# Fetching the experts' rows by an indexed transfer instead of by a selection matmul

## The diff under test

From the second pair on, the rows are fetched and not gathered by matmul. During the first two items VectorE adds the high and low rows of each tile of tokens into `x_rows`, and GpSimd stores them to `token_rows` in the chip's memory. In the second item of a pair TensorE multiplies `sel` with the row numbers (`row_num`, less 288, so that an empty slot gets row 288, a row of zeros), VectorE turns the sums into integers, and GpSimd starts two indirect transfers of 128 rows each into `x_rows`. TensorE then transposes them, 16 blocks of 128x128 a pair. The last half chunk of `down` now comes after those transposes, and the first half of the next item's `gate` 0 is moved ahead of the scatter. VectorE's selection stands at group 1 of the item and not at 3; its side steps are taken one at a time, not two, over two items. The first pair is gathered as before.

```diff
+       ("row_no", TT)]
...
+        row_num = nc.alloc_sbuf_tensor_at("row_num", [P, TT, 2], F32R, offset=num_at)
...
+        slot_row = sb("slot_row", [P, 2], U32)
+        x_rows = nc.alloc_sbuf_tensor_at("x_rows", [P, 2, D_MODEL], F32, offset=h_at)
+        token_rows = nc.dram_tensor("token_rows", [TT * P, D_MODEL], F32, kind="Internal").ap()
...
+            def number_rows(p):
+
+                pe.wait_ge(sel_ready, p + 1)
+                pe.wait_ge(row_num_set, 1)
+                for e in range(2):
+                    for t in range(TT):
+                        last = mm(bank[7][:, 300 + 2 * e:302 + 2 * e], sel[:, t, e * W:(e + 1) * W],
+                                  row_num[:, t, :], start=(t == 0), stop=(t == TT - 1))
+                last.then_inc(row_sums, 1)
+
+            def turn_pair(p, q):
+
+                pe.wait_ge(x_rows_in, 32 * p)
+                for k in range(2 * q, 2 * q + 2):
+                    for e in range(2):
+                        at = k % 2 * 2 * W + e * W
+                        last = nc.tensor.transpose(bank[2 + q % 2][:, at:at + W], x_rows[:, e, k * P:(k + 1) * P], ident)
+                last.then_inc(gathered, 1)
...
-                hidden("gate", 0)
+                hidden("gate", 0, (1,) if begun else (0, 1))
...
                     hidden("gate", g)
+                    if g == 3 and after == "pair":
+                        number_rows(x_next)
                     turn(g - 1)
...
                 if after == "pair":
-                    gather_pair(x_next, 0)
-                    gather_pair(x_next, 1)
+                    turn_pair(x_next, 0)
+                    turn_pair(x_next, 1)
                 if after == "one":
                     gather_one(i + 1, 0)
-                for half in range(2):
-                    down(E_GROUPS - 1, half)
+                down(E_GROUPS - 1, 0)
                 if after == "pair":
                     for q in (2, 3):
                         pe.wait_ge(x_lo_done, 4 * x_next + q - 1)
-                        gather_pair(x_next, q)
+                        turn_pair(x_next, q)
+                down(E_GROUPS - 1, 1)
+                if after == "pair":
+                    hidden("gate", 0, (0,), i + 1, 0, 4 * x_next)
...
+                dve.wait_ge(r_start, KB)
+                for t in range(2):
+                    V.tensor_tensor(x_rows[:, t, :], h_tok_hi[:, t, :].bitcast(F32), h_tok_lo[:, t, :].bitcast(F32),
+                                    ALU.add).then_inc(rows_staged, 1)
+                    yield
+                for _ in range(CPI - CUT_AHEAD - KB):
+                    yield
+                dve.wait_ge(rows_out, 32)
+                V.tensor_tensor(x_rows[:, 0, :], h_tok_hi[:, 2, :].bitcast(F32), h_tok_lo[:, 2, :].bitcast(F32),
+                                ALU.add).then_inc(rows_staged, 1)
+                yield
...
+                            if g == 1 and after == "pair":
+                                select(bass.ds(2 * x_next, 1), bass.ds(2 * x_next + 1, 1))
                             if g == 3 and after == "pair":
-                                select(bass.ds(2 * x_next, 1), bass.ds(2 * x_next + 1, 1))
+                                dve.wait_ge(row_sums, x_next)
+                                V.tensor_scalar(slot_row[:, :], bank[7][:, 300:304:2], float(TOKENS), None,
+                                                ALU.add).then_inc(slot_row_ready, 1)
...
-                        next(beside, None)
                         next(beside, None)
...
+                    for t in range(TT):
+                        pool.wait_ge(rows_staged, t + 1)
+                        G.dma_start(token_rows[t * P:(t + 1) * P, :], x_rows[:, t % 2, :]).then_inc(rows_out, 16)
+                    pool.wait_ge(rows_out, 16 * TT)
+                    for pair in range(1, PAIRS):
+                        pool.wait_ge(slot_row_ready, pair)
+                        for e in range(2):
+                            G.indirect_dma_start(
+                                out=x_rows[:, e, :], out_offset=None, in_=token_rows[:, :],
+                                in_offset=bass.IndirectOffsetOnAxis(slot_row[:, e:e + 1], 0)).then_inc(x_rows_in, 16)
```

More of the change, by code:

```diff
@@ L29 @@
 I32 = mybir.dt.int32
+U32 = mybir.dt.uint32
 P = 128
@@ L83 @@
 CST = [("ident", P), ("before", P), ("inv_count", MB * TOKENS), ("slot", W), ("rank8", N_EXPERTS),
-       ("valid", TT), ("upper", 1), ("extra_no", MAX_EXTRA), ("earlier", CAND * CAND), ("cand_expert", CAND)]
+       ("valid", TT), ("upper", 1), ("extra_no", MAX_EXTRA), ("earlier", CAND * CAND), ("cand_expert", CAND),
+       ("row_no", TT)]
 CST_ALL = sum(n for _, n in CST)
@@ L157, in build @@
         assert odd_at + 2 * 4 * GB * W <= nc.sbuf_base
+        num_at = (nc.sbuf_base + 4 * TT * W + 31) // 32 * 32
         bs = sb("bs", [P, DEPTH, MB, TOKENS])
+        assert num_at + 8 * TT <= nc.sbuf_base
+        row_num = nc.alloc_sbuf_tensor_at("row_num", [P, TT, 2], F32R, offset=num_at)
         pool_at = (nc.sbuf_base + 31) // 32 * 32
@@ L313, in build @@
         pad_ready, r_start = sem("pad_ready"), sem("r_start")
+        rows_staged, rows_out, row_sums = sem("rows_staged"), sem("rows_out"), sem("row_sums")
+        row_num_set = sem("row_num_set")
+        slot_row_ready, x_rows_in = sem("slot_row_ready"), sem("x_rows_in")
         route, exp_done, chosen_ready, pos_ready = (sem("route"), sem("exp_done"),
@@ L847, in _, with item, hidden @@
             pe.sem_inc(scattered, PAIRS * KB)
-            def item(i, e, x_from, n_scat, after, x_next=None):
-                def hidden(kind, g):
+            def item(i, e, x_from, n_scat, after, x_next=None, begun=False):
+                def hidden(kind, g, halves=(0, 1), i=i, e=e, x_from=x_from):
                     out = bank[2 * (g % 2) + (kind == "up")][:, 0:GC]
-                    for half in range(2):
+                    for half in halves:
                         p = item_place[kind, g, half]
@@ L943, in _ @@
             for j in range(PAIRS - 1):
-                item(2 * j, 0, 4 * j, j + PAIRS, "hold")
+                item(2 * j, 0, 4 * j, j + PAIRS, "hold", begun=j > 0)
                 item(2 * j + 1, 1, 4 * j, j + PAIRS, "pair", j + 1)
-            item(N_EXPERTS - 2, 0, 4 * (PAIRS - 1), N_EXPERTS - 1, "hold")
+            item(N_EXPERTS - 2, 0, 4 * (PAIRS - 1), N_EXPERTS - 1, "hold", begun=True)
             pe.wait_ge(table_ready, 1)
@@ L1839, in item @@
                     V.memset(scat[0][:, :].bitcast(F32), 0.0)
+            V.tensor_copy(row_num[:, :, :], const("row_no").unsqueeze(2).broadcast_to([P, TT, 2])).then_inc(row_num_set, 1)
             beside = extra_items()
             item(0, 0, PAIRS, "hold", beside=beside)
+            item(1, 1, PAIRS, "pair", 1, beside=beside)
             for _ in beside:
                 pass
-            item(1, 1, PAIRS, "pair", 1)
             with dve.Fori(1, PAIRS - 1) as j:
@@ L1974, in constants @@
     c["cand_expert"] = np.tile(np.arange(CAND) % N_EXPERTS, (P, 1))
+    c["row_no"] = np.arange(P)[:, None] + P * np.arange(TT)[None, :] - TOKENS
     return np.concatenate([c[n].reshape(P, size) for n, size in CST], axis=1).astype(np.float32)
```

## What the kernel has to compute

```python
def moe_swiglu(h, w_router, w_gate, w_up, w_down):
    logits = (h @ w_router).astype(jnp.float32)
    top_logit, top_e = lax.top_k(logits, TOP_K)
    gates = jax.nn.softmax(top_logit, axis=-1).astype(h.dtype)
...
    def expert_block(args):
        tok, e = args
        xb = h_pad[tok]
        return (jax.nn.silu(xb @ w_gate[e]) * (xb @ w_up[e])) @ w_down[e]
...
    return jnp.zeros((T, D), h.dtype).at[sorted_tok].add(y_assign * w_assign[:, None])
```

## The kernel as it stood

| | |
|---|---|
| time, median of 3 runs (lowest to highest) | 1541.32 us (1538.1 to 1541.64) |
| the profiled execution's own time / its span | 1540.11 / 1538.0 us |
| TensorE busy (share of the span) | 1512.8 us (98%) |
| VectorE busy | 1248.5 us (81%) |
| ScalarE busy | 967.7 us (63%) |
| GpSimd busy | 60.1 us (4%) |
| moved by DMA | 429.20 MB, mean 279 GB/s |
| granted TensorE clock, mean | 0.996 |

### Profiler output for the unedited kernel

How to read it: one execution, slowest core, us unless ns; L and a number is a source line. 1 busy time by engine, 2 the same in 40 slices (tenths; PEclk the granted TensorE clock), 3 DMA queues, 4 the chain that set the end, 5 groups by cost and what they waited for, 6 DMA issues and landing times.

```text
span 1538.0 us, 21257 instructions
## 1 busy us (share of the span) xinstructions
PE 1512.8 (98%) x8131; PEld 1311.5 (85%) x8131; DVE 1248.5 (81%) x1306; ACT 967.7 (63%) x904; POOL 60.1 (4%) x81
## 2 busy tenths in 40 slices
PE   9999999999998999999999999999999999999998
PEld 8969999999996778888888888888888888888886
DVE  7978555544797699999898898889899988899884
ACT  5645333344553667777777777777777776777773
POOL 3402000000020000000000000000000000000000
PEclk9999999999999999999999999999999999999999
DMA  9726544444242299999979999979999998999980
GB/s 341 153 85 202 182 161 162 162 164 169 82 140 83 104 353 379 369 363 372 369 286 375 378 359 365 377 288 356 379 365 370 380 351 301 370 369 369 371 327 31
DMA packets 65320, 429.20 MB, mean 279 GB/s; under 512 B 9168, under 2 KB 13200, under 8 KB 13776
## 3 DMA queue, kind: packets, MB, share of 16 engines
q1 hardware_dynamic: 60320, 424.67, 74.2%
q0 software_dynamic: 1984, 2.10, 0.9%
q10 hardware_dynamic: 2928, 1.18, 0.3%
HBM read 425.55 MB, written 2.37 MB: 278 GB/s over the span
## 4 chain that ended last, share of the span: by engine, by line
issue 66%; PE 27%; DVE 4%; ACT 1%; DMA 1%; POOL 0%; SPq 0%; ACTq 0%; DVEq 0%; POOLq 0%
PE bank L526 21%; PE bank L660 2%; DVE work L1456 1%; DMA ring<-in_w_e_gate 1%; PE bank L550 1%; PE bank L505 1%; DVE w_lo L1245 1%; ACT w_hi L994 0%; PE bank L488 0%; ACT h L1030 0%; PE bank L472 0%; PE bank L516 0%; DVE r L1312 0%; DMA h<-in_x_t 0%; DVE work L1361 0%
## 5 line engine op out<-in xcount | busy, mean ns | idle before, releaser
L1798 DVE TENSOR_TENSOR w_lo<-ring,w_hi 128x2048 fp32r<-128x2048 f32 x320 | 730.8, 2290 | 93.2 <-ACT w_hi L1181 92.5
L1181 ACT ACTIVATE w_hi<-ring 128x2048 fp32r<-128x2048 f32 x320 | 612.9, 1917 | 170.8 <-PE bank L833 170.8
L833 PE MATMUL bank<-w_hi,x_hi 128*128 128x512 f32 x896 | 354.9, 396 | 2.1 <-DVE w_lo L1798 1.7
L833 PE MATMUL bank<-w_hi,x_lo 128*128 128x512 f32 x896 | 349.4, 390 | 0.0
L833 PE MATMUL bank<-w_lo,x_hi 128*128 128x512 f32 x896 | 348.7, 389 | 0.0
L833 PEld LDWEIGHTS bank<-w_hi,x_hi 128*128 128x128 f32 x896 | 168.3, 188 | 38.0 <-issue 3.2
L526 PE MATMUL bank<-x_hi,w_hi 128*128 128x290 f32 x664 | 199.3, 300 | 0.6 <-DVE w_lo L1245 0.5
L833 PEld LDWEIGHTS bank<-w_hi,x_lo 128*128 128x128 f32 x896 | 168.2, 188 | 35.9
L526 PE MATMUL bank<-x_lo,w_hi 128*128 128x290 f32 x664 | 197.5, 297 | 0.0
L526 PE MATMUL bank<-x_hi,w_lo 128*128 128x290 f32 x664 | 197.0, 297 | 0.0
L833 PEld LDWEIGHTS bank<-w_lo,x_hi 128*128 128x128 f32 x896 | 168.5, 188 | 32.9
(11 more groups left out here) (264 smaller groups left out, 1854.7 us busy)
## 6 DMA issues: line engine op xcount, KB each, us to landing
ring<-in_w_e_gate SPq DMA_DIRECT2D x112, 1024.0 KB, 6.8
ring<-in_w_e_up SPq DMA_DIRECT2D x112, 1024.0 KB, 6.9
ring<-in_w_e_down SPq DMA_DIRECT2D x112, 1024.0 KB, 7.0
ring<-in_w_in SPq DMA_DIRECT2D x16, 1024.0 KB, 5.9
ring<-in_w_ff_gate SPq DMA_DIRECT2D x14, 1024.0 KB, 5.6
ring<-in_w_ff_up SPq DMA_DIRECT2D x14, 1024.0 KB, 4.9
ring<-in_w_ff_down SPq DMA_DIRECT2D x14, 1024.0 KB, 4.9
ring<-in_w_out SPq DMA_DIRECT2D x8, 1024.0 KB, 9.3
```

Of the source, the lines that this page charges most:

```text
L833: ins = mm(out, x, w[slot][:, columns], start=(first and n == 0), stop=(last and n == 2), skip_group_check=True)
L1181: A(w_hi[(CUT0 + p) % SPLIT][:, :], ring[(START + p) % SLOTS][:, :], ACT.Copy).then_inc(hi_done, 1)
L1798: V.tensor_tensor(w_lo[(CUT0 + p) % SPLIT][:, :], ring[(START + p) % SLOTS][:, :], w_hi[(CUT0 + p) % SPLIT][:, :].bitcast(F32), ALU.subtra ...
```

## Measured

Change in run time: -0.6%.

The changed kernel takes 1530.89 us (median of 4 runs, 1529.94 to 1531.5) against 1541.48 us for the kernel before in 4 runs (1538.1 to 1542.68). The ratio is 0.994, with a 95% interval of 0.9921 to 0.9959. That is 10.6 us less, and by the interval 6 to 12 us. The spans of the two profiled executions are 1538.0 and 1529.7 us.

The account below looks back on a forecast made before the run. The prediction took TensorE to bound the expert stage, its matmuls running without gaps: 11.4 us saved minus 3 us of new waiting, about 8.4 us off 1541.3, so 1533 us, with a range of 1526 to 1541 us.

Parts of the forecast that it names:

- 11.4 us off TensorE's work: Expert stage: 16 transposes and six short row-number matmuls replace 48 gathering matmuls, saving 3.8 us per pair, three times.
- 3 us of new waiting: At the pair boundaries, between scatter and next weights, TensorE waits for VectorE: 1 us per pair, 3 us in all.
- The price of the swap: On TensorE, per pair: 5.7 us of gather goes, 1.4 of transposes and 0.5 of row numbers come, leaving 3.8.
- the loss of the gather as a pause for VectorE: Pair boundary: VectorE used to catch up during the gather; one reason for the 1 us of new waiting per pair.
- the half chunk moved ahead of the scatter: Next item's first matmuls: only one chunk remains between scatter and next weights; other reason for 1 us waiting per pair.
- let the row additions hide behind the matmuls: VectorE's three row sums should hide behind TensorE's matmuls, as the ring holds several chunks; no time was charged.
- The transfers did hide: Staging of rows, 1.5 MB written and 3 MB read back, should hide behind the matmuls; no time was charged.
- the strongest way to the other side: Rival: with 3% to spare, 4.7 MB of row traffic stalls TensorE 13 us; with waiting, 1546 us; chance of slower 0.09.

## Afterwards

### Why the prediction was right, and where its steps missed

The prediction said 1533 us, as 11.4 us off TensorE's work less 3 us of new waiting. The kernel took 1530.89 us against 1541.48 us, and the direction, the main mechanism (fewer matmuls on the engine that sets the end) and the range held.

**Main cause: TensorE executes fewer matmuls, and it sets the end.** In the trace of the kernel before, two bursts of 24 gathering matmuls took 2.87 us each; in the changed one, two bursts of 8 transposes take 0.79 us each. With the gather put back into the changed kernel and all else kept, each of the three items that fetch a pair grew by 4.0 us, the stage by 11.9 us from the first item to the last, and the kernel took 1543.33 us, 1.001 of the kernel before (0.9996 to 1.0024). Nothing else of the change makes up for that.

**The price of the swap was 0.3 to 0.5 us a pair too good.** The prediction took 3.8 us a pair: 5.7 for the gather, less 1.4 for the transposes and 0.5 for the row numbers. Measured were 5.74, 1.58 and 0.65 us, thus 3.5 us by these rows; the gather put back gives 4.0 us less 0.65, thus 3.35. The 0.16 us between the two stand in the timelines as well: the first matmul behind a burst runs longer to the next one's start behind transposes (first two lines, after) than behind the gather (last two, before).

```profile
764.63 0.47 PE L863 MATMUL bank<-w_hi,ad_hi 128*128 128x512 f32 x1
764.94 0.39 PE L863 MATMUL bank<-w_lo,ad_hi 128*128 128x512 f32 x1
...
766.03 0.39 PE L833 MATMUL bank<-w_hi,ad_hi 128*128 128x512 f32 x1
766.26 0.40 PE L833 MATMUL bank<-w_lo,ad_hi 128*128 128x512 f32 x1
```

That is 0.31 us against 0.23 us, twice a pair. The transposes were priced nearly right because the prediction went by the distance between starts: their recorded duration is 272 ns each, but eight of them take 0.79 us, 99 ns each. The Trainium skill, TensorE: Matmul & The Clock Gate, Part 4: PE-mode transpose, gives about 275 ns for a transpose within a kernel, measured on a 128x128 block of bf16. The recorded duration of the fp32 blocks here, 272 ns, is close to that.

**The new waiting was half of the estimate.** The prediction put 1 us a pair on the sums, slot masks and cut that VectorE owes between the scatter and the next weights. That wait is in the trace of the changed kernel, in the place that was named, right behind the transposes of the slot gates:

```profile
780.80 0.55 PE L923 MATMUL bank<-cst,bs 128*128 128x128 f32 x3
781.72 0.50 PE L863 MATMUL bank<-w_hi,x_hi 128*128 128x512 f32 x1 [0.36 <-DVE w_lo L1847]
```

The next matmul starts 0.92 us after the first of the three transposes. In the kernel before:

```profile
784.10 0.55 PE L893 MATMUL bank<-cst,bs 128*128 128x128 f32 x3
784.58 0.50 PE L833 MATMUL bank<-w_hi,x_hi 128*128 128x512 f32 x1
```

There it is 0.48 us. The items right behind a scatter grew by 0.4, 0.7 and 0.4 us, 1.5 us in all and not 3. The prediction gave two reasons, the loss of the gather as a pause for VectorE and the half chunk moved ahead of the scatter. With the gather put back into the changed kernel the waits stayed, at 0.35, 0.67 and 0.36 us; with the half chunk put back behind the scatter they were gone. So it is the moved half chunk that makes them, and the gather does not take them away.

**What the moved half chunk is for was missed.** The prediction counted it only as a cause of waiting. With the half chunk put back behind the scatter the stage took 3.9 us more: TensorE waited 5.0 us, three times 1.7 us, for the low parts of the items' outputs. In the kernel before, 2.87 us of gathering stood between the last matmul of `down` and the scatter, and there was no such wait; the half chunk covers that time now. The 1.5 us of waiting that it causes are already taken off in these 3.9 us.

**The side steps were missed, and they did not all hide.** The side steps are small VectorE operations slipped in behind its cuts of the weights, the three row additions among them. The prediction gave the others no term and let the row additions hide behind the matmuls. In the kernel before, two side steps followed each cut in the first item. In the stretch from 540 to 560 us VectorE was busy for 19.66 of 20 us and TensorE for 18.69, and TensorE's longest wait there, 0.79 us, ended with VectorE's cut:

```profile
540.00:560.00 20.00, 18.69 (x82) 14.38 (x81) 19.66 (x30) 13.37 (x9) 0.00 (x0) 1.00 0.94 347
...
553.32 0.47 PE L833 MATMUL bank<-w_hi,ad_hi 128*128 128x512 f32 x1 [0.79 <-DVE w_lo L1798]
```

After the change:

```profile
540.00:560.00 20.00, 20.00 (x92) 16.53 (x91) 19.96 (x20) 14.65 (x10) 0.61 (x1) 1.00 0.98 381
```

TensorE is busy throughout. The first two row additions, at 557.2 and 560.6 us, did hide: from 536 to 671 us TensorE has no wait for VectorE. The first item fell from 121.4 to 119.1 us. Spreading the steps and nothing else, in the kernel before, took 2.9 us off the stage, 2.8 of them in the first item, and the kernel took 0.9978 of the time before (0.9963 to 0.9994); its second item stayed at 128.9 us. In the changed kernel part of this is given back in the second item, where a side step behind each cut, a row addition and the earlier selection meet. The timeline of TensorE there:

```profile
677.02 0.39 PE L863 MATMUL bank<-w_hi,ad_lo 128*128 128x512 f32 x1
678.57 0.47 PE L863 MATMUL bank<-w_hi,x_hi 128*128 128x512 f32 x1 [1.16 <-DVE w_lo L1847]
```

With the side steps of the changed kernel all taken in the first item again, two at a time, the second took 125.5 us and not 127.3, so they cost it 1.8 us. The other steps alone cost the second item nothing in the kernel before; how the 1.8 us divide between the third row addition and the steps beside the earlier selection was not separated.

**The transfers did hide.** The row traffic was the strongest way to the other side, at 1546 us, since the transfers' share left only 3%. The kernel that fetched the rows and still gathered by matmuls stayed at 1543.33 us, with no wait of TensorE on a transfer. Nor does a wait of ScalarE, which reads each chunk of weights first, end with a transfer in the changed kernel's expert stage. Nor did the share of 0.97 mean that only 3% was left: in one stretch of 20 us the changed kernel moved 405 GB/s, as the last section shows. In the changed kernel, the instruction that fetches the rows, and its time to landing:

```profile
L1994 POOL DMA_INDIRECT x_rows<-token_rows,slot_row x6: 2095/2270/2739, 711.4 to 1201.8; - x6
...
DMA to landing us min/median/max: 10.6/11.4/12.3
```

The first two fetches start at 711.4 and 713.95 us and are read at 763.84 us, so a landing time of 12 us leaves some 38 us to spare. The Trainium skill, DMA: Bandwidth & Descriptors, Anatomy of one DMA — SWDGE (gpsimd) path, fits a transfer from GpSimd as 2.0 us plus its size at 436 bytes per ns; an estimate by it for 512 KB is 3.2 us. The traces show 10.6 to 12.3 us for the indexed fetches and 5.1 to 10.2 us for the three plain stores of the same size, beside a weight stream that keeps the transfer engines 0.98 busy; here the measurement decides.

**The sum of the stage.** From the first item's slot gates to the last one's: 12.0 us off for transposes in place of matmuls, 2.0 us on for the row numbers, 1.5 us on for the wait behind the scatters, 2.3 us off in the first item, 1.8 us on in the second. That is 9.0 us, which is what the two traces differ by (862.5 and 853.5 us). With the gather put back, all but the first term remain, 3.0 us on, and that trace shows 2.9 us (865.4 against 862.5). The difference of the medians, 10.6 us, lies between 6 and 12 us by its interval. So the near hit of 1533 us is in part luck, as it rests on errors that partly cancel: the swap was priced too well, the waiting too badly, and VectorE's side steps not at all.

### What to carry to other kernels

Where TensorE runs without gaps, price a swap of its instructions by the distance between starts, not by their durations: 48 selection matmuls against 16 transposes is 5.74 against 1.58 us. Count the first matmul behind the burst too; here it was 0.08 us longer behind transposes. When a burst is taken out, ask what it was covering, and put other ready work there; here half a chunk of the next item's matmuls saved 3.9 us. Side work of an engine that stands one step ahead of the bottleneck has to fit into its slack chunk by chunk; in the first item two small steps behind each 2.29 us cut were too many and one was not, but in the second item even one was too many where a row addition and the selection fell in as well (a wait of 1.16 us).

### What the runs showed of the hardware that was not expected

The transfer engines could still give more where the share read 0.97: in the stretch from 560 to 580 us, in which two 512 KB stores of rows fell, the changed kernel moved 405 GB/s at a share of 1.00, against 360 GB/s at 0.97 before. The kernel before stands first:

```profile
560.00:580.00 20.00, 19.85 (x90) 16.06 (x89) 19.47 (x24) 13.80 (x10) 0.00 (x0) 1.00 0.97 360
560.00:580.00 20.00, 19.92 (x89) 16.11 (x88) 18.75 (x12) 14.40 (x9) 0.54 (x1) 1.00 1.00 405
```

A busy share of 0.97 at 370 GB/s was thus not a ceiling of the rate.
